# GpSimd builds the pooling band, an earlier spread, halves for the first tiles, and another order of loads, mixes and projections in the first stage

## The diff under test

- The table of 512 columns (four windows) is no longer loaded for tile 0: GpSimd makes the band with memsets and selections and copies the first 16 tokens of each window from a loaded table. The tables that are loaded for tiles 0 and 1 have 192 columns, the others follow after tile 2.
- The row of `pool_scale` lies in one partition, its products with ones have one row, and they stand ahead of the first mix. The 16 products that keep TensorE busy at the start become 11. The memset of the row's other partitions goes, and so does the load queue's wait for it.
- The squares of tiles 0 and 1 are summed in halves, one on ScalarE and one on VectorE.
- Maps 0 and 1 load ahead of tile 1. On ScalarE the root of tile 1 and on VectorE its table stand behind the first two maps.
- TensorE projects the first two groups of tile 0 between the first and the second mix.
- Tile 2 too is split into its two parts by halves, and the fourth mix waits for one half at a time.
- VectorE instead of GpSimd adds tile 6 to x.
- One gating product of the MLP (i = CLASSIC + 3) moves behind another addition on VectorE. Code for splits on GpSimd that was never used goes.

```diff
--- before.py
+++ after.py
@@ -124,17 +124,17 @@
     pads = (CORES - 1 - chunk) * P
     s, t = np.arange(P)[:, None], np.arange(P)[None, :]
     wide = max(WINDOWS)
-    tables = []
+    t = t[:, :wide]
+    first_tokens = []
     for tile in range(SEQ // P):
-        main = []
+        heads = []
         for win in WINDOWS:
             inside = (s <= t) & (s > t - win)
             count = np.minimum(t + 1, win) if tile * P == pads else win
-            main.append(inside / count - (s == t))
-        tables.append(np.stack(main, axis=1))
-    first_tokens = [table[:, :, :wide].reshape(P, -1) for table in tables[1:]]
-    before = np.stack([(s - P > t[:, :wide] - win) / win for win in WINDOWS], axis=1).reshape(P, -1)
-    pool = np.concatenate([tables[0].reshape(P, -1), *first_tokens, before], axis=1).astype(np.float32)
+            heads.append(inside / count - (s == t))
+        first_tokens.append(np.stack(heads, axis=1).reshape(P, -1))
+    before = np.stack([(s - P > t - win) / win for win in WINDOWS], axis=1).reshape(P, -1)
+    pool = np.concatenate([first_tokens[0], before, *first_tokens[1:]], axis=1).astype(np.float32)
 
 
     last, first = np.arange(wide)[:, None] - wide, np.arange(wide)[None, :]
@@ -335,7 +330,7 @@
         pw_raw = place("pw_raw", [P, KT, GW], F32, "G", 12 * TILE)
         pw_hi = place("pw_hi", [P, KT, GW], F32R, "G", 16 * TILE)
         pw_lo = place("pw_lo", [P, KT, GW], F32R, "G", 18 * TILE)
-        pool_scale_b = place("pool_scale_b", [P, d], F32, "G", 21 * TILE)
+        scale_row = place("scale_row", [1, d], F32, "G", 21 * TILE)
         conv = [place("conv0", [P, 2, SEQ], F32, "T"), place("conv1", [P, 2, SEQ], F32, "G", 17 * TILE)]
         KH = KT // 2
         QUAD = KH * HALF * 4
@@ -366,10 +361,12 @@
         junk = place("junk", [P, d], BF16, "T")
         gain_post = place("gain_post", [P, d], F32, "T", 4 * KB)
         FIRST_COLS = G * WMAX
-        mix_m = place("mix_m", [P, G * P + TT * FIRST_COLS], F32, "T", 8 * KB)
-        mix_first = mix_m[:, G * P:].rearrange("p (t n) -> p t n", t=TT)
-        before_m = mix_first[:, TT - 1, :]
-        before_mix = place("before_mix", [P, EDGE_FIRST - 1, FIRST_COLS], F32, "T", 12 * KB)
+        band = place("band", [P, G * P], F32, "T", 8 * KB)
+        mix_m = place("mix_m", [P, (TT + 1) * FIRST_COLS], F32, "T", 10 * KB)
+        first_of = [mix_m[:, FIRST_COLS * (t + (t > 0)):FIRST_COLS * (t + (t > 0) + 1)] for t in range(TT)]
+        before_m = mix_m[:, FIRST_COLS:2 * FIRST_COLS]
+        FIRST_TABLES = 3 * FIRST_COLS
+        before_mix = place("before_mix", [P, EDGE_FIRST - 1, FIRST_COLS], F32, "T", 13 * KB)
         gain_pre = place("gain_pre", [P, d], F32, "C")
         AW = SEQ // 4
         ang_a = place("ang_a", [P, AW], F32, "C")
...
...
@@ -517,11 +516,18 @@
         def mix_bank(t):
             return 4 if t == 1 else 0
 
-        HALVED_TILES = 2
+        ADDED_BY_DVE = TT - 2
+        HALVED_TILES = 3
+        HALVED_ROOTS = 2
+
+        def half_root(t):
+            return stat[:, TH + t, 6:8]
 
         def split_parts(t):
 
             return t + 1 + min(t + 1, HALVED_TILES)
+
+        FIRST_PROJECTED = 2
 
         def tokens_of(n):
 
@@ -726,15 +732,16 @@
                 sp.dma_start(pw_raw[:, part, :], maps[:, part, :]).then_inc(pw_in[g], 16)
 
             load_tile(0)
-            sp.dma_start(mix_m[:, 0:G * P], pool_tables[:, 0:G * P]).then_inc(table_in[0], 16)
-            sp.wait_ge(rows_cleared, 1)
-            sp.dma_start(pool_scale_b[0:1, :], first_row(pool_scale)).then_inc(rows_in[0], 16)
+            sp.dma_start(mix_m[:, 0:FIRST_TABLES], pool_tables[:, 0:FIRST_TABLES]).then_inc(table_in[0], 16)
+            sp.dma_start(scale_row[:, :], first_row(pool_scale)).then_inc(rows_in[0], 16)
+            sp.dma_start(small[:, :], small_tables).then_inc(small_in, 16)
+            load_map(0)
+            load_map(1)
             load_tile(1)
-            sp.dma_start(mix_m[:, G * P:], pool_tables[:, G * P:]).then_inc(table_in[1], 16)
-            sp.dma_start(small[:, :], small_tables).then_inc(small_in, 16)
-            for g in range(G):
-                load_map(g)
+            load_map(2)
+            load_map(3)
             load_tile(2)
+            sp.dma_start(mix_m[:, FIRST_TABLES:], pool_tables[:, FIRST_TABLES:]).then_inc(table_in[1], 16)
             edge_rows = x.rearrange("(t s) c -> s t c", s=P)[P - WMAX:, EDGE_FIRST - 1:TT - 1, :]
             sp.dma_start(x_edge[0:EDGE_ROWS, :], edge_rows).then_inc(edge_in, 16)
             sp.dma_start(edge_m[0:EDGE_ROWS, :], edge_tables).then_inc(edge_in, 16)
@@ -811,13 +818,32 @@
                 tt(x_sb, x_sb, y_sb, ALU.add).then_inc(x1_done, 1)
 
 
+            chain = Tally(pool, pool_chain)
+            table = band[:, :].rearrange("p (g t) -> p g t", g=G)
+            for g, win in enumerate(WINDOWS):
+                last = pool.memset(table[:, g, :], 1.0 / win)
+                chain.mark(last)
+            chain.wait()
+            chain.mark(pool.affine_select(table, table, pattern=[[0, G], [1, P]], compare_op=ALU.is_ge, fill=0.0,
+                                          base=0, channel_multiplier=-1))
+            for g, win in enumerate(WINDOWS):
+                chain.wait()
+                chain.mark(pool.affine_select(table[:, g, :], table[:, g, :], pattern=[[-1, P]], compare_op=ALU.is_ge,
+                                              fill=0.0, base=win - 1, channel_multiplier=1))
+                chain.wait()
+                chain.mark(pool.affine_select(table[:, g, :], table[:, g, :], pattern=[[-1, P]],
+                                              compare_op=ALU.not_equal, fill=1.0 / win - 1.0, base=0,
+                                              channel_multiplier=1))
+            pool.wait_ge(table_in[0], 16)
+            chain.wait()
+            pool.tensor_copy(table[:, :, 0:WMAX],
+                             first_of[0].rearrange("p (g n) -> p g n", g=G)).then_inc(band_done, 1)
+
             for g in range(G):
                 ks = slice(g * GC, (g + 1) * GC)
                 pool.wait_ge(pw_hi_done, g + 1)
                 tt(pw_lo[:, ks, :], pw_raw[:, ks, :], f32(pw_hi[:, ks, :]), ALU.subtract).then_inc(pw_split, 1)
 
-
-            chain = Tally(pool, pool_chain)
 
             def combine_tokens(t):
 
@@ -839,8 +865,11 @@
                 tt(of[T4], of[T4], first_lo[:, high, :], ALU.add).then_inc(t_sum, 1)
 
             for t in range(TT):
-                add(t, t, x_p[:, t, :], y_stp[:, t % 4, :])
-                pool.wait_ge(x1_done, t + 1)
+                if t == ADDED_BY_DVE:
+                    pool.wait_ge(added_by_dve, 1)
+                else:
+                    add(t, t, x_p[:, t, :], y_stp[:, t % 4, :])
+                    pool.wait_ge(x1_done, t + (t < ADDED_BY_DVE))
                 pool.dma_start(x_scr[t], x_p[:, t, :]).then_inc(x_stored[t // TH], 16)
             pool.wait_ge(mix_scaled, TH)
             pool.wait_ge(edge_mixed, 1)
@@ -1093,7 +1114,7 @@
                 last.then_inc(tr_done, 1)
 
 
-            FIRST_IDLE, X2_IDLE = 16, 4
+            FIRST_IDLE, X2_IDLE = 11, 4
 
             def mix_edges():
 
@@ -1108,12 +1129,15 @@
 
             def pool_mix(t):
                 pe.wait_ge(mix_scaled, t + 1)
+                halved = t == HALVED_TILES
                 if t >= 2:
-                    pe.wait_ge(d_split, split_parts(0 if t == 2 else t - 1))
+                    pe.wait_ge(d_split, split_parts(0 if t == 2 else t - 1) - halved)
                 dst = pair(mix_bank(t)).rearrange("p (k n) -> p k n", k=KT)
 
                 for c in range(KT):
                     g = c // GC
+                    if halved and c == KT // 2:
+                        pe.wait_ge(d_split, split_parts(t - 1))
                     last = mm(dst[:, c, :], x_p[:, t, c * P:(c + 1) * P], mix[:, t % 4, g * P:(g + 1) * P],
                               start=(c % (KT // 2) == 0), stop=(t == 0 and c % (KT // 2) == KT // 2 - 1))
                 if 0 < t < EDGE_FIRST:
@@ -1158,18 +1182,19 @@
             def spread(row, bank):
 
                 for n in range(2):
-                    last = mm(ps[:, bank + n, :], ones[:, :], row[:, n * HALF:(n + 1) * HALF], start=True, stop=True)
+                    last = mm(ps[:, bank + n, :], ones[0:1, :], row[:, n * HALF:(n + 1) * HALF], start=True, stop=True)
                 last.then_inc(rows_spread, 1)
 
             pe.wait_ge(eps_done, 1)
             keep_busy(FIRST_IDLE, 5)
+            pe.wait_ge(rows_in[0], 16)
+            spread(scale_row, SCALE_BANK)
             pool_mix(0)
-            pe.wait_ge(rows_in[0], 16)
-            spread(pool_scale_b, SCALE_BANK)
+            pool_project(0, range(0, G // 2))
             pool_mix(1)
-            for half in range(2):
-                for t in range(HALVED_TILES):
-                    pool_project(t, range(G // 2 * half, G // 2 * (half + 1)))
+            pool_project(1, range(0, G // 2))
```

(67 more changed lines are left out.)

## The program it belongs to

```python
def reference(x, positions, norm_gain, pool_w, pool_scale, ret_w_in, ...):   # x: (1, 1024, 1024)
    for layer in range(2):
        gains = norm_gain[layer]
        h = rms_norm(x, gains[0])
        m = pool_mixer(h, pool_w[0], pool_scale[0]) if layer == 0 else retention(h, ...)
        x = x + rms_norm(m, gains[1])
        h = rms_norm(x, gains[2])
        x = x + rms_norm(conv_glu(h, w_up, conv_w, conv_b, w_down), gains[3])
    return x

def pool_mixer(h, w_groups, scale):          # windows 2, 4, 8, 16, one for each group of 256 channels
    # per group g: diff = mean of the last POOL_WINDOWS[g] tokens (fewer at the start) - the token
    ...
    y = jnp.einsum('bsgc,gcd->bsgd', diff, w_groups).reshape(b, s, d)
    return y * scale
```

## The kernel as it stood

| | before |
|---|---|
| time, median of 3 runs | 1087.68 us (1087.33 to 1088.64) |
| profiled execution | 1087.95 us; span of its slowest core 1086.1 us |
| spans of the 8 cores | 1082.1 to 1086.1 us |
| granted clock of the 8 cores | 0.995 to 0.999 |
| TensorE busy | 1073.5 us, 99% of the span |
| VectorE, ScalarE, GpSimd busy | 768.1, 475.3, 316.2 us |
| DMA | 194.97 MB, mean 180 GB/s |

### Its profile

The page is one execution under the profiler, slowest core; times in us unless marked ns, Lnnn a source line. Parts: engine busy times, 40 slices in busy tenths (PEclk is TensorE's granted clock), DMA queues, the critical chain, the costliest instruction groups (busy, mean ns, idle before and its releaser), DMA issues.

```text
span 1086.1 us, 15751 instructions; the slowest of 8 cores (1082.1 to 1086.1 us)
## 1 busy us (share of the span) xinstructions
PE 1073.5 (99%) x6232; PEld 945.5 (87%) x6232; DVE 768.1 (71%) x989; ACT 475.3 (44%) x718; POOL 316.2 (29%) x330
## 2 busy tenths in 40 slices
PE   8999999999999999999999999999999999999997
PEld 7998888888888888888888888898889999999996
DVE  4799999888898898877966778983453402435366
ACT  5764454434344443435544347661216211124365
POOL 2469368366374554110010003110004100301120
PEclk9899999999999999999999999999999999999999
DMA  8531356655544645438858875853238625999992
GB/s 232 202 117 39 108 140 155 141 153 138 133 134 120 175 97 165 117 76 237 251 174 234 259 236 181 263 203 111 86 105 278 217 79 178 339 318 327 287 292 83
DMA packets 69163, 194.97 MB, mean 180 GB/s; under 512 B 8129, under 2 KB 9745, under 8 KB 69090
## 3 DMA queue, kind: packets, MB, share of 16 engines
q1 hardware_dynamic: 50386, 138.74, 41.0%
q0 software_dynamic: 18560, 55.09, 18.9%
q10 hardware_dynamic: 144, 0.13, 0.0%
HBM read 160.90 MB, written 40.89 MB: 186 GB/s over the span
## 4 chain that ended last, share of the span: by engine, by line
PE 85%; DVE 10%; ACT 2%; issue 2%; DMA 1%; POOL 0%; DVEq 0%; SPq 0%; ACTq 0%
PE ps L1054 21%; PE ps L1055 21%; PE ps L1056 21%; PE ps L1347 16%; DVE conv L2101 2%; PE ps L1117 1%; PE ps L1389 1%; DVE ring_lo L1972 1%; PE ps L1092 1%; DVE w_lo L1922 1%; DVE t_lo L2122 1%; ACT conv L1654 1%; DMA mix_m<-in_pool_tables 1%; DVE y_stp L1988 1%; DVE conv L2117 0%
## 5 line engine op out<-in xcount | busy, mean ns | idle before, releaser
L1054 PE MATMUL ps<-a_hi,w_hi 128*128 128x512 f32 (+1 forms) x416 | 149.5, 359 | 0.2 <-DVE w_lo L1922 0.2
L1056 PE MATMUL ps<-a_hi,w_lo 128*128 128x512 f32 (+1 forms) x416 | 148.3, 356 | 0.0
L1055 PE MATMUL ps<-a_lo,w_hi 128*128 128x512 f32 (+1 forms) x416 | 148.3, 356 | 0.0
L1054 PE MATMUL ps<-ring_hi 128*128 128x512 f32 x308 | 120.3, 391 | 0.2 <-DVE ring_lo L1972 0.2
L1056 PE MATMUL ps<-ring_hi,ring_lo 128*128 128x512 f32 x308 | 119.9, 389 | 0.0
L1055 PE MATMUL ps<-ring_lo,ring_hi 128*128 128x512 f32 x308 | 119.9, 389 | 0.0
L2101 DVE SCALAR_TENSOR_TENSOR conv<-u_t,cols,conv 128x1023 f32<-128x1023 f32 x80 | 106.5, 1332 | 18.1 <-ACT conv L1654 16.5
L1056 PE MATMUL ps<-t_hi,sum_lo 128*128 128x512 f32 x240 | 93.4, 389 | 0.0
L1054 PE MATMUL ps<-t_hi,sum_hi 128*128 128x512 f32 x240 | 93.4, 389 | 0.0
L1055 PE MATMUL ps<-t_lo,sum_hi 128*128 128x512 f32 x240 | 93.4, 389 | 0.0
L1054 PEld LDWEIGHTS ps<-a_hi,w_hi 128*128 128x128 f32 x416 | 78.6, 189 | 11.6 <-issue 0.3
(11 more groups left out here) (332 smaller groups left out, 2561.2 us busy)
## 6 DMA issues: line engine op xcount, KB each, us to landing
w_raw<-in_weights SPq DMA_DIRECT2D x94, 512.0 KB, 4.9
raw_more<-in_weights SPq DMA_DIRECT2D x48, 512.0 KB, 9.7
w_own<-in_weights SPq DMA_DIRECT2D x32, 512.0 KB, 8.1
sum_scratch<-conv POOLq DMA_DIRECT2D x52, 256.0 KB, 4.4
w_raw<-in_weights SPq DMA_DIRECT2D x44, 256.0 KB, 4.5
w_raw<-sum_scratch SPq DMA_DIRECT2D x42, 256.0 KB, 3.7
w_raw<-g_scratch SPq DMA_DIRECT2D x32, 256.0 KB, 3.6
g_scratch<-conv POOLq DMA_DIRECT2D x11, 512.0 KB, 5.5
```

The costliest lines, as they stand in the source:

```text
L1054: mm(dst, lhs[0], rhs[0], start=start, stop=False, skip_group_check=more)
L1055: mm(dst, lhs[0], rhs[1], start=False, stop=False, skip_group_check=more)
L1056: return mm(dst, lhs[1], rhs[0], start=False, stop=stop, skip_group_check=more)
```

## Expected

Bound: a chain of waits up to 23 us, and TensorE with hardly a gap from about 120 us. Terms 0, minus 1.1, minus 0.6 and minus 0.7 sum to minus 2.4 us; predicted 1085.3 us, range 1081.9 to 1088.6.

## Measured

About level: a run takes 0.43% more time than it did.

| | before | after |
|---|---|---|
| median of 6 runs each | 1088.56 us | 1092.67 us (1090.59 to 1094.83) |
| ratio of after to before | | 1.0043 (95% interval 1.0032 to 1.0054) |
| profiled execution | 1087.95 us | 1090.59 us |
| spans of the cores in it | 1082.1 to 1086.1 us | 1086.4 to 1088.9 us |
| second mix starts, 8 cores | 11.0 to 12.7 us | 16.3 to 16.7 us |

The changed kernel is slower: 0.43% by the ratio, 4.1 us between the medians. In some executions, whatever the kernel, the cores of one die run at a lower clock and the time is some per cent longer, as in one of the six before (1219.33 us); the ratios, and the medians under Experiments, leave these out. The profiled execution of the changed kernel was the fastest of its six; in three of the six one core had a span of 1091.2 to 1093.1 us.

A forecast was written before the change was run, and what follows sets the result against it.

The forecast's parts named there:

- near 13 us as before: Second mix on TensorE: start unchanged, as tile 0 is projected ahead, its root follows two map copies, maps load before tile 1.
- a sum of 0 up to the third mix: Start of the kernel: first mix some 2 us earlier, given back before the second mix; about 0 in all.
- The first mix was to start 2 us earlier: Start of the kernel: table transfer and spread (1.72 us) leave the chain, so the first mix starts some 2 us earlier.
- The guess that the band would be ready near 7 us: Ahead of the first mix: the band, 13 small operations that no profile row shows, is ready near 7 us.
- The strongest way to the other side: TensorE idles 2 to 3 us between mix 0 and first projection, clock halved, old dip stays: 1090.5 us; slower 0.11.
- the old dip of the clock: Granted clock 0.53 from 28 to 34 us, estimated 3.2 us lost; fewer gaps may remove some: minus 0.6 us mean.
- Halves for tile 2: Behind the third mix: half the wait for tile 2's copy and 1.24 us subtraction drops out, minus 1.1 us.
- Tile 6's addition on VectorE: Ahead of the transposes: VectorE instead of GpSimd shortens a chain for which TensorE waited 1.5 us; minus 0.7 us.

## Looking back

### Why the prediction was wrong

The prediction said 1085.3 us (1081.9 to 1088.6), a little faster; the time was 1092.67 us. In what follows a mix is the 8 products of a tile of 128 tokens with the banded table, the spread is the products that bring the row of `pool_scale` to all partitions, a map is one of the four weight matrices of the projection, and a map's remainder is what GpSimd gets by subtracting ScalarE's float32r copy from it.

**The main cause: TensorE's second mix was put behind a projection that isn't ready, and the work that prepares that mix behind the same chain.** The prediction said that the second mix would start near 13 us as before, so that the gain of the earlier first mix would just be given back, a sum of 0 up to the third mix. It started at 16.3 to 16.7 us on all 8 cores (11.0 to 12.7 before), and the third mix at a median of 27.8 instead of 22.1 us. With the order of the engines and of the loads put back and the rest of the change kept, the kernel took 1086.1 us, 0.9981 of the kernel before; with the engine orders of the change and the old loads it took 1092.5 us, 1.0043. With the old loads the engine orders thus cost 0.62%. With the change's own loads they cost 0.25%, as putting back the engine orders alone gave 1090.1 us, 1.0018. The whole rise goes only with both. What is still lost at the end of this stage isn't won back: on core 0 the last transposes of the pooling stage began 5.7 us later (82.83 against 77.16), and the span was 5.8 us longer.

**Why 13 us was wrong.** The prediction looked at when the second mix's own data would be there and not at the engine's queue. TensorE works its list in order: the projection waits for the first maps' remainders, made by ScalarE's copies, which stand behind the eviction of the first mix (10.6 to 11.6 us), and by GpSimd, to 13.5 us. Then 12 products take 3.3 us at the lower clock (2.5 us where TensorE was kept busy and the clock was at its higher level, 0.7 us of it a wait for the second map's remainder). Each wait in front of the mix delays it whole. The table of the second mix was late as well, at 15.7 us. So TensorE's order alone can't be all of it: with the projection out of the way, but ScalarE and VectorE in their new order, the mix would, by this trace, still have had no table before 15.7 us. The three were put back together only, and how the cost divides among them was not measured. One reason why the table was late shows in its squares. On core 3 VectorE took 0.69 us for tile 0's half, and 1.67 us for tile 1's, while GpSimd ran its subtraction:

```profile
5.29 0.69 DVE L2041 SCALAR_TENSOR_TENSOR junk<-x_p 128x512 bf16<-128x512 f32 x1 [4.22 <-DMA x_p<-in_x]
...
12.13 2.95 POOL L845 TENSOR_TENSOR pw_lo<-pw_raw,pw_hi 128x512 fp32r<-128x512 f32 x2 [6.05 <-ACT pw_hi L1646]
12.28 1.67 DVE L2041 SCALAR_TENSOR_TENSOR junk<-x_p 128x512 bf16<-128x512 f32 x1
...
15.21 0.44 DVE L2065 TENSOR_SCALAR mix<-band,stat 128x448 f32<-128x448 f32 x1
```

With engine and load orders back the same instruction took 0.69 us, at 8.9 us on this core, before GpSimd's subtraction began at 12.7. The Trainium skill, in "SBUF — State Buffer", section "Who interferes with whom", has it that a VectorE instruction with two SBUF inputs contends with a GpSimd instruction that reads SBUF; these two lengths agree.

**The order of the loads.** The prediction counted two maps ahead of tile 1 as part of the same sum of 0. Under the changed engine orders that was right by chance: 1.0043 with either order of loads. Under the old engine orders it costs 0.37%: 1090.1 us against 1086.1 us. There, on core 5, tile 1 lands 1.6 us later, TensorE idles 2.6 us, and on four of eight cores the clock then stayed at its lower level to 22 us or later.

**The first mix was to start 2 us earlier.** It didn't. On the core where it had been latest (9.13 us) it began at 8.17, 1.0 us earlier. Five of the eight cores began at 7.4 to 7.8 us before, near the end of TensorE's own first products; after, all began between 7.4 and 8.4, and the median went from 7.6 to 7.9. The guess that the band would be ready near 7 us was good: on the slowest core it was there at 6.1 us and its scaled table at 6.7. The prediction took the slowest core's row for all. What now ends last ahead of the first mix is the spread, so there was hardly a gain that could be given back.

**The strongest way to the other side came, in its main part.** It was said to give 1090.5 us: an idle stretch of 2 to 3 us behind the first mix, a halved clock from there, and the old dip of the clock still there. The idle stretch was 3.0 us, and the clock was at its lower level, on four cores from there and on four from the first mix on; the old dip mostly went. The chance given to a slower kernel, 0.11, was far too low. And most of the delay was there without the lower clock. With TensorE kept busy in that stretch the clock was back from 14 us on; the third mix then came at 26.3 us on core 3, where it came at 27.0 in the changed kernel and at 21.8 before, and the kernel took 1091.4 us, 1.0031; with the spread over 128 rows, which took away the earlier fall of the clock, 1090.9 us, 1.0023. Both stay above the kernel before; with the orders put back it was 1086.1 us, 0.9981, although five of eight cores still fell to the lower clock between 8 and 10 us. No run took away both falls at once, so what the clock costs in all is open: the two runs won 0.12% and 0.20%, if these add up half of what the orders did (0.62%).

**Halves for tile 2: minus 1.1 us.** The mechanism was right, the sum wasn't. On core 3 the fourth mix came 0.8 us sooner behind the third, and the fifth 1.2 us later behind the fourth, with a new wait of 1.1 us for VectorE behind ScalarE. Putting back the square root that the change moved behind tile 2's copies on ScalarE took that wait to 0.65 us and no time off the kernel. So what the halved copy and subtraction of tile 2 won was lost again one tile later. Why the rest of the wait is there was not found.

**The old dip of the clock: minus 0.6 us as a mean.** Seven of eight cores had the dip before, and it left six of them. But the clock now fell earlier and longer: up to 46 us it took an estimated 4.7 us as a mean of the cores, where it had taken 2.4 (from the granted clock of each 2 us). The term had the wrong sign.

**Tile 6's addition on VectorE: minus 0.7 us.** The wait shrank as forecast; what it is worth in time no run shows alone. TensorE waited 1.5 us ahead of the last transposes before and 0.8 us after, and from the fifth to the last of the eight tiles' transposes it took 15.1 us instead of 16.0 on core 0. The kernel with the orders put back keeps this, and is 0.19% faster than before.

### What to carry to other kernels

When work is put ahead of other work in an engine's list, price it by when its last input is there, not by its length: its whole wait is passed on to all behind it, and here to the engines that wait for that in turn. Try an order of loads together with the order of the engines that use them: here the old loads won 0.37% with the old engine orders and nothing with the changed ones. Read the start of a chain on every core, not on the slowest alone.

### What the runs showed of the hardware

Not expected: TensorE's clock fell though it had been busy from 1.13 us on with gaps of at most 0.4 us. In the changed kernel and the five variants that kept the products with one row (1x512, ones with the row of scales), the lower clock came between 6 and 10 us on 34 of 48 cores; with the same products over 128 rows, 127 of them zeros, on none of 8. Ahead of the fall stood the row products and, in part, the first mix. It came on all cores whose clock had risen before the row products. On ten others the 11 products took 5.06 us and the row products 2.01 to 2.31 us instead of 1.98, so the clock rose only within them, and on none of these did it fall before 12 us.

A second one: the first 11 products (22 records) didn't bring the clock up on every core. On the 4 cores left of those 48 they took 5.06 us and the spread behind them 3.78 us instead of 1.98, so it ran at the lower level to its end, though the row of the clock says 1.00. With the old loads alone put back, core 2 (span 1093.3 us, that run's longest):

```profile
1.12 5.07 PE L1180 MATMUL ps<-ones 128*128 128x128 f32 x22 [1.12 <-DVE stat L2037]
6.12 3.78 PE L1185 MATMUL ps<-scale_row,ones 1*128 1x512 f32 x4
9.83 2.50 PE L1141 MATMUL ps<-mix,x_p 128*128 128x128 f32 x10
```

```profile
8.00:10.00 2.00, 2.00 (x4) 0.50 (x3) 0.00 (x0) 0.00 (x0) 0.00 (x0) 1.00 1.04 291
```

The Trainium skill, "TensorE: Matmul & The Clock Gate", section "What's actually happening", has it that the lower clock is the default and that activity lifts it; the slow start agrees: the first 22 records of 128x128 took 4.07 to 5.07 us on the 48 cores, where 16 such records took 1.95 to 2.05 us at the higher level.

So the level of the clock ahead of its first recorded change is better read from the length of a known product. It matters because the slowest core sets the time: with the changed engine orders three profiled executions had such a core, its third mix came at 30.1 to 33.8 us, and each time it had the longest span of the eight. That the cores of 1091 to 1093 us in the changed kernel's other executions are of this kind is likely but not shown, as they have no trace. The kernel before had 16 such products (32 records), and its first mix behind them took 1.95 to 2.05 us on all 8 cores. Whether 16 products would help the changed kernel was not tried.
